# A fifteenth gate-and-up tile in seven products, and four reordered steps around it

**Profiler page.** How to read it: one execution, slowest core, us unless ns; L and a number is a source line. 1 busy time by engine, 2 the same in 40 slices (tenths; PEclk the granted TensorE clock), 3 DMA queues, 4 the chain that set the end, 5 groups by cost and what they waited for, 6 DMA issues and landing times.

```text
span 860.6 us, 17207 instructions
## 1 busy us (share of the span) xinstructions
PE 819.7 (95%) x7342; PEld 775.4 (90%) x7342; DVE 529.0 (61%) x828; ACT 382.8 (44%) x589; POOL 202.3 (24%) x157
## 2 busy tenths in 40 slices
PE   5999999998999998998999899999999999899996
PEld 4989999887979998994599899999999999899995
DVE  5969998898347635112325987888888868210013
ACT  6535414667645324122424754555545557322221
POOL 4100001110550251430025130202020224845430
PEclk9999999999999999999999999999999999999998
DMA  9211212625554394318412323222232342433302
GB/s 332 68 57 50 75 50 99 203 78 179 187 166 136 120 399 162 98 50 341 197 37 87 98 75 99 98 99 99 99 99 99 98 128 70 148 98 98 105 1 100
DMA packets 31294, 104.99 MB, mean 122 GB/s; under 512 B 3930, under 2 KB 7002, under 8 KB 28786
## 3 DMA queue, kind: packets, MB, share of 16 engines
q1 hardware_dynamic: 31218, 103.90, 35.7%
HBM read 96.28 MB, written 6.71 MB: 120 GB/s over the span
## 4 chain that ended last, share of the span: by engine, by line
PE 75%; DVE 10%; ACT 5%; DMA 4%; issue 2%; SPq 1%; POOL 1%; DVEq 0%; ACTq 0%
PE pj L696 14%; PE pj L698 14%; PE pj L697 14%; DMA w_raw<-in 4%; PE aux L703 3%; PE aux L705 3%; PE aux L704 3%; PE pj L703 3%; PE pj L705 3%; PE pj L704 3%; PE pj L1314 2%; PE aux L1245 2%; DVE h_lo L1913 1%; PE aux L778 1%; PE pj L1022 1%
## 5 line engine op out<-in xcount | busy, mean ns | idle before, releaser
L660 POOL TENSOR_TENSOR w_lo<-w_raw,w_hi 128x512 fp32r<-128x512 f32 x106 | 147.5, 1413 | 495.7 <-ACT w_hi L1458 495.6
L696 PE MATMUL pj<-h_hi,w_hi 128*128 128x260 f32 x720 | 207.2, 288 | 14.5 <-POOL w_lo L660 12.6
L698 PE MATMUL pj<-h_hi,w_lo 128*128 128x260 f32 x720 | 204.0, 283 | 0.0
L697 PE MATMUL pj<-h_lo,w_hi 128*128 128x260 f32 x672 | 190.0, 283 | 0.0
L1458 ACT ACTIVATE w_hi<-w_raw 128x1024 fp32r<-128x1024 f32 x78 | 82.5, 1057 | 183.4 <-PE pj L698 146.2
L696 PEld LDWEIGHTS pj<-h_hi,w_hi 128*128 128x128 f32 x720 | 136.2, 189 | 16.7 <-POOL w_lo L660 12.9
L698 PEld LDWEIGHTS pj<-h_hi,w_lo 128*128 128x128 f32 x720 | 136.1, 189 | 0.0
L697 PEld LDWEIGHTS pj<-h_lo,w_hi 128*128 128x128 f32 x672 | 127.0, 189 | 0.3
L660 POOL TENSOR_TENSOR wx_lo<-w_raw,wx_hi 128x512 fp32r<-128x512 f32 x36 | 48.3, 1365 | 105.2 <-ACT wx_hi L1458 105.2
L2587 DVE TENSOR_TENSOR conv<-pj,rinv 128x520 f32<-128x520 f32 x7 | 4.9, 700 | 83.3 <-PE pj L698 83.3
L696 PE MATMUL pj<-h_hi,wx_hi 128*128 128x260 f32 x176 | 50.0, 284 | 0.8 <-DVE h_lo L1913 0.8
(11 more groups left out here) (484 smaller groups left out, 2343.1 us busy)
## 6 DMA issues: line engine op xcount, KB each, us to landing
w_raw<-in SPq DMA_DIRECT2D x126, 512.0 KB, 3.7
caches<-in SPq DMA_DIRECT2D x14, 1024.0 KB, 12.4
vpg<-in SPq DMA_DIRECT2D x16, 256.0 KB, 3.0
kpg<-in SPq DMA_DIRECT2D x12, 256.0 KB, 3.0
x<-in SPq DMA_DIRECT2D x4, 520.0 KB, 7.8
out<-x SPq DMA_DIRECT2D x16, 130.0 KB, 1.9
out<-kT SPq DMA_DIRECT2D x1, 1040.0 KB
far<-in SPq DMA_DIRECT2D x1, 1024.0 KB, 4.7
```

The costliest lines, as they stand in the source:

```text
L660: nc.gpsimd.tensor_tensor(lo[:, part], w_raw[:, raw_of(n) % 4, part], hi[:, part].bitcast(F32), ALU.subtract).then_inc(lo_done, 1)
L696: pe.matmul(out, s_hi, m_hi_, start=first, stop=False)
L697: pe.matmul(out, s_hi, m_lo_, start=False, stop=False)
L698: ins = pe.matmul(out, s_lo, m_hi_, start=False, stop=last)
```

**Old kernel.**

| | us |
|---|---|
| time, median of 3 runs | 864.0 (860.53 to 864.13) |
| the profiled execution | 862.45 |
| its span | 860.6 |
| TensorE busy | 819.7 (95%) |
| VectorE busy | 529.0 (61%) |
| ScalarE busy | 382.8 (44%) |
| GpSimd busy | 202.3 (24%) |
| 600 to 700 us: TensorE, VectorE, ScalarE busy | 98.75, 82.89, 52.27 |

**Reference program.**

```python
D_MODEL = 1024
D_FF = 2816
CONV_W = 3

def _conv_ffn(h, prev, w_gate, w_up, conv_w, conv_b, w_down):
    t = h.shape[1]
    gate_in = h @ w_gate
    buf = jnp.concatenate([prev.astype(gate_in.dtype), gate_in], axis=1)
    conv = conv_b
    for j in range(CONV_W):
        conv = conv + conv_w[j] * buf[:, j:j + t]
    out = (jax.nn.gelu(conv) * (h @ w_up)) @ w_down
    return out, buf[:, -(CONV_W - 1):]
```

**Patch.** Tiles 2, 6, 10, 14 and 18 were the plain ones between the runs; now they are 1, 5, 9, 13 and 17, and tiles 2 to 4, 6 to 8, 10 to 12, 14 to 16 and 18 to 20 take seven products: fifteen tiles. In tiles after the first of a run, the high part of the fourth weight unit is made after the copy of the chain's first result, and its low part after the first early read. The high part of the third down block is made between the splits of the activations instead of after sixteen of them. At the end of the two residual additions, the last square is added before a low part is made.

```diff
-    0, 4, 8, 12, 16, 26, 34, 42, 50, 58, 130, 154)
+    0, 4, 8, 12, 16, 26, 34, 42, 50, 58, 132, 156)
-RUNS = tuple((c, tuple(range(c + 1, min(c + 4, FT - 1)))) for c in range(2, FT - 2, 4))
+RUNS = tuple((c, tuple(range(c + 1, min(c + 4, FT - 1)))) for c in range(1, FT - 2, 4))
...
@@ ScalarE
             ff_open(0)
-            high(UNIT[2])
-            high(UNIT[2] + 1)
-            last_tap(1)
-            high_seven(3, 0)
-            ff_open(1)
+            high_seven(2, 0)
...
                 for t in run:
                     copy_chain(t, 0)
                     if t > run[0]:
+                        high_seven(t, 3)
                         ff_open(t - 1)
...
                         high_seven(t + 1, 2)
                         last_tap(t)
-                        high_seven(t + 1, 3)
...
             act.wait_ge(block_done, UNIT[FT - 1])
-            high_a(0, 4)
             high(N_DOWN + 1)
+            high_a(0, 6)
             last_tap(FT - 1)
-            high_a(4, 8)
+            high(N_DOWN + 2)
+            high_a(6, 10)
             ff_open(FT - 1)
-            high_a(8, 16)
-            high(N_DOWN + 2)
+            high_a(10, 16)
             act.wait_ge(block_done, N_DOWN)
             high_a(16, FT)
...
@@ VectorE
                     if s == 7:
                         split_low(7, gain, at_ + 8)
+                    add_square(j0 + s, s == 0, T, group)
+                    if s == 7:
                         low(base + s + 2)
-                    add_square(j0 + s, s == 0, T, group)
...
             multiply(0)
-            evict_gate(1)
-            first_taps(1)
-            multiply(1)
             for c, run in RUNS:
...
                     read_first(t)
+                    if t > run[0]:
+                        low_seven(t, 3)
                     if t < run[-1]:
                         low_seven(t + 1, 0)
...
                         low_seven(t + 1, 2)
                         first_taps(t)
-                        low_seven(t + 1, 3)
```

**Outcome.** Change in run time: -0.32%.

The changed kernel takes 860.12 us (median of 20 runs, 857.63 to 863.21) against 862.99 us for the kernel before (20 runs): ratio 0.9968, 95% interval 0.9954 to 0.9982. By that ratio it is 2.8 us faster, where 6.5 us had been forecast. One execution of the kernel before (1150.22 us) fell in a slow state of the chip and is left out of the ratio; without it that kernel's median is 862.48 us. The profiled execution of the changed kernel took 860.26 us, its span is 858.5 us.

The account below looks back on a forecast made before the run. The prediction took TensorE to bound the kernel where the change acts; its terms, -1.4 - 2.5 - 2.4 - 1.2 + 1.0 = -6.5 us, gave 857.5 us, 8 times in 10 within 854.5 to 861.0.

Parts of the forecast that it names:

- Tile 2 saves 12 matmuls, 1.4 us: Gate and up tile 2: 84 matmuls instead of 96, at about 0.12 us each, save 1.4 us.
- The first seven-product tile stalls TensorE for 1 us: Tile 2: VectorE's mid read ends at about 515.3, TensorE reaches the seventh product at about 514.4; costs 1 us.
- The copy behind which the last unit's high part was moved saves 2.4 us: Chain's first copy: TensorE's wait of 0.6 us, four times, goes as the last unit's high part moves; saves 2.4 us.
- The third down block saves 2.5 us: Third down block: TensorE's wait goes with its high part made before most of sixteen activation splits; saves 2.5 us.
- The feature sums overlap the low part, 1.2 us: Two feature sums: square goes first, VectorE finishes both operations when it did, only the sums overlap; saves about 1.2 us.
- The other side, VectorE behind in every run, about 866 us: Runs of three: VectorE, behind from tile 2 on, stalls TensorE 2 us in each of five; about 866 us.

Follow-up runs that it names:

- the second kernel: The changed kernel with, in the last tile of each run, the second copy made before the plain tile's high part: 856.57 us, ratio 0.9931 to the kernel before.

**Why the prediction was right in direction and too large.**

The forecast was 857.5 us, 6.5 us faster than 864.0; measured were 860.12 against 862.99, 2.8 us faster. The direction held and the time lies in the range (854.5 to 861.0); two of the five terms of the sum failed, and they are more than the whole shortfall. So that the time lies in the range is in part luck: with the terms as the traces show them, the sum is about -0.3 us, and 864.0 less that would have been outside. The rest came from a kernel before that was measured 1 us faster over 20 runs than over the first 3, and from the clock (below).

The main cause of the small gain is tile 2. As the fifteenth tile in seven products it took 14.64 us, where it took 11.48 us as a plain tile, because TensorE waited 2.73 us for ScalarE's copy of the chain's first partial result, queued behind the gelu of tile 1 and the making of a weight block's high part, and then ran at the lower clock until 512.5 us. With that copy alone moved ahead of the gelu, tile 2 took 11.54 us and the kernel 857.3 us. With the fifteenth tile taken back and everything else kept, the kernel took 854.36 us. So even with the copy in time the fifteenth tile costs more than it saves: tile 2 is then no shorter than a plain tile, and the fifth run of three brings a slow third tile.

- **Tile 2 saves 12 matmuls, 1.4 us.** As a count it held: a seven-product tile without a wait takes 10.05 us, a plain one 11.49. Tile 2 never got there. Even in the kernel before with nothing but the fifteenth tile added it took 11.51 us.
- **The first seven-product tile stalls TensorE for 1 us. Failed.** The step put the stall at the seventh product, behind VectorE's mid read (it takes a partial result out of PSUM before the seventh product writes there), and asked only what VectorE had to finish. The queue that bound was ScalarE's: its copy stood behind a gelu that waited for VectorE, and it was wanted after the second product, not before the seventh. The wait was 2.73 us, 0.25 us more came at the first product, and the clock cost some 1.6 us (14.64 less 10.05 of work, the wait, and about 0.25 us of restart and issue). In place of +1.0 the cost was 4.6 us over a seven-product tile's work, and 0.3 us ahead of it. About VectorE the step was right: from the first weight sums to the end of the mid read it counted 14.0 us, and with the copy moved they took 13.81, which would have held TensorE some 1.2 us (an estimate: the mid read ended 9.86 us into the tile, the seventh product is due at about 8.6).
- **The copy behind which the last unit's high part was moved saves 2.4 us. Failed.** The step took a wait that has one named cause and counted it as gone when that cause moved. The third tiles of the runs of three took 10.92 or 10.93 us before, four times, and 10.84 to 10.88 us after: under 0.3 us in all for four of them. TensorE waited 0.25 us for the first copy, and then 0.37 us for the second, which stood behind the gelu and the plain tile's high part. With the second copy ahead of that high part they took 10.41 us. The fifteenth tile also made a fifth run of three, so a fifth such tile loses 0.8 us, which the sum left out.
- **The third down block saves 2.5 us.** The wait went, as said. The size was 1.6 us: a wait of 0.93 us came up in the first down block, for the low part of an activation. VectorE's six splits there took 4.84 us, where they had taken 3.85, and one of its taps 1.84 instead of 0.75 us, the tap and the beginning of the splits while GpSimd made the low part that had been moved forward (721.44 to 724.44 us). That GpSimd's work slowed VectorE's there is read from the overlap; no run took it away.
- **The feature sums overlap the low part, 1.2 us.** Right in mechanism, and too small: 0.80 and 1.86 us, 2.66 in all. The step said that VectorE would finish both operations when it did. But the square's addition had taken 1.77 us beside GpSimd's low part, which began at 486.51; ahead of it, it took 0.69 us. At the second residual the low part then took its 1.22 us, and a small operation behind it grew in its place, from 0.33 to 1.43 us. Of this gain 1.5 us was lost again at tile 2, since TensorE came there earlier and VectorE did not: the copy's wait was 1.21 us in the kernel with the fifteenth tile alone and 2.73 us in the changed one.
- **The other side, VectorE behind in every run, about 866 us.** It didn't happen: VectorE caught up by tile 3, and tiles 3 to 20 took 190.87 us against 190.35.

The stretches of the two traces add up to only -0.3 us, and the timed runs say -2.8. The rest is not fully settled. One trace is one execution, and in a stretch that the change doesn't touch, 252 us to the first residual, two traces of the kernel before differ by 2.6 us. The clock is a part of that: from 256 to 264 us it was 0.79 in one and 1.00 in the other, an estimated 1.7 us of the 2.6. It is a part of the timed difference too: it averaged 0.9923 in 23 executions of the kernel before and 0.9942 in the 20 of the changed kernel, which on 860 us is an estimated 1.6 us of full-rate time. Among executions with a mean clock of 0.993 to 0.995, the 5 of the kernel before average 861.1 us and the 17 of the changed one 859.9, only 1.2 us apart. The pause at the feature sums, gone now, took the clock down in one of the two traces of the kernel before and not in the other. That the change raised the mean clock by taking this pause away fits the runs: with the pause kept and only the fifteenth tile added the mean was 0.9922, with the pause gone and fourteen tiles 0.9962. It isn't shown by a run that changes the pause alone.

**What to carry to other kernels.**

When an engine's copy gates TensorE, list what stands ahead of it in that engine's queue and what each of those waits for; an operation that waits for a third engine holds back everything behind it. A wait whose last cause is moved is only as much shorter as the next item of the same queue allows, so ask for the second cause before counting the whole wait. And time saved ahead of a fixed chain on another engine is paid back at the next meeting point: here 1.5 of 1.86 us.

**What the runs showed of the hardware.**

- A pause of 2.73 us (2.75 in the second kernel) in a stream of matmuls went with about 3.4 us at the lower clock, which began during the pause or just behind it, in the traces of two kernels (tile 2 took 14.64 and 14.38 us). With pauses of 1.21 and 0.74 us in the same place the clock stayed full, in one trace each. The length of one pause doesn't decide it alone: in the two traces of the kernel before, the same pause at the feature sums (1.8 us) took the clock down once and once not.
- The kernel before, unchanged, took between 857.27 and 865.72 us in 23 executions on one chip, and the executions differ in their mean granted clock, 0.998 in the fastest and 0.989 in the slowest.
- VectorE's addition of 128 by 520 elements in float32 took 1.77 us when it ran beside GpSimd's subtraction (in two traces of the kernel before, and in that of the kernel with the fifteenth tile alone) and 0.69 us when it ran ahead of it.
